# The mLSTM output gate's projection, moved from the input projection into the prompt recurrence

### What does this kernel compute?

```python
def mlstm_mixer(xn, w_in, b_i, b_f, g_head, w_out, c0, n0, m0):
    q, k, v, o, ig, fg = jnp.split(xn @ w_in, ...)      # widths 512, 512, 1024, 1024, 8, 8; D_MODEL = 1024
    ...
    (c, n, m), h = lax.scan(mlstm_chunk, (c0, n0, m0), (qc, kc, vc, li, lf))
    h = h * lax.rsqrt(jnp.mean(h * h, axis=-1, keepdims=True) + EPS)
    h = h.reshape(bsz, t, A_V_WIDTH) * g_head
    h = (h * jax.nn.sigmoid(o)).astype(xn.dtype)
    return h @ w_out, c, n, m
```

### Which lines change?

The 2 output-gate blocks leave `w_in`, which keeps 4. A new `OutGate` makes the same columns in 4 blocks of 256, 36 tiles, each in two runs of 12 matmuls; 4 runs stand ahead of the recurrence and the other 68 at the beginnings of its 32 units. Its weights lie over x in SBUF, so x is loaded a second time behind the last product, and the first block of `w_out` waits for that. The sigmoid becomes a tanh and a scaled sum. The gate takes two PSUM banks, for which the scores keep one buffer instead of two; the loops over chunks are written out.

```diff
-    def __init__(self, s):
-        self.xth, self.xtl = s.sb("xth", [P, KC, T_ALL], fp32r), s.sb("xtl", [P, KC, T_ALL], fp32r)
-        self.gate_raw = s.sb("gate_raw", [P, KC, 2 * A_H])
-        self.gate_w = [s.sb(f"gate_w{i}", [P, KC, 2 * A_H], fp32r) for i in range(2)]
-        self.raw_b, self.raw_a = s.sb("raw_b", [P, 2 * D]), s.sb("raw_a", [P, 2 * D])
+    def __init__(self, s, xth, xtl, low, gate_w):
+        self.xth, self.xtl = xth, xtl
+        ends = list(accumulate((0, 2 * D, D, Linear.BANKS * CB, KC * 2 * A_H)))
+        self.raw_b, self.gain, self.wide, gate_raw = (low[:, a:b] for a, b in zip(ends, ends[1:]))
+        self.gate_raw, self.gate_w = gate_raw.rearrange("p (k n) -> p k n", k=KC), gate_w
+        self.raw_a = s.sb("raw_a", [P, 2 * D])
         pairs = [[s.sb(f"w{i}{part}", [P, KC * CB], fp32r) for part in "hl"] for i in range(2)]
         self.w = [(h[:, :], l[:, :]) for h, l in pairs]
-        self.wide, self.gain = s.sb("wide", [P, Linear.BANKS * CB]), s.sb("gain", [P, D])
         self.bank = [s.ps(f"bank{i}", [P, CB]) for i in range(8)]
...
+        if self.late:
+            self.late.early_sp(sp)
...
+            self.late.early_pool(pool)
...
                 if mode == "residual":
                     dve.wait_ge(self.psum_ready, u + 1)
+                    if self.x_again and b == 0:
+                        dve.wait_ge(self.g.x_loaded[t], 32)
                     xs = self.g.x[:, t, bl * CB:(bl + 1) * CB]
                     dve.tensor_tensor(xs, self.y[k][:, :], xs, ALU.add).then_inc(self.psum_used, 1)
...
+class OutGate:
+    W = CB // 2
+    BLOCKS = A_H * A_V // W
+    PARTS = 2
+    HALF = KC // PARTS
+    TILES = BLOCKS * NT
+    RUNS = TILES * PARTS
+    BANKS = 2
+    SLOTS = 3
+    EARLY = 4
+
+    def __init__(self, g, s, xth, xtl, w, target, x_read):
+        self.g, self.xth, self.xtl, self.target, self.x_read = g, xth, xtl, target, x_read
+        self.wv = w.rearrange("(k p) n -> p k n", p=P)
+        x, n = g.x[:, :, :].rearrange("p t d -> p (t d)"), KC * self.W
+        self.wh, self.wl = g.gate_high, g.gate_low
+        self.raw = x[:, 4 * n:4 * n + self.HALF * self.W].rearrange("p (k n) -> p k n", k=self.HALF)
+        names = ("loaded", "high", "split", "psum_ready", "psum_used", "halved")
+        self.loaded, self.high_sem, self.split_done, self.psum_ready, self.psum_used, self.halved = (s.sem(f"og_{n}") for n in names)
+        self.stored = [s.sem(f"og_stored{i}") for i in range(self.SLOTS)]
+
+    def place(self, s, banks):
+
+        self.bank = banks
+        self.stage = s.sb("og_stage", [P, self.SLOTS, self.W])
+        self.half = s.sb("og_half", [P, 1])
+
+    def to(self, u):
+        return self.bank[u % self.BANKS][:, 0:self.W]
+
+    def load(self, sp, p):
+        b, part = divmod(p, self.PARTS)
+        if p:
+            sp.wait_ge(self.split_done, p)
+        else:
+            sp.wait_ge(*self.x_read)
+        sp.dma_start(self.raw, self.wv[:, part * self.HALF:(part + 1) * self.HALF, b * self.W:(b + 1) * self.W]).then_inc(self.loaded, 16)
+
+    def split(self, pool, p):
+        b, part = divmod(p, self.PARTS)
+        ks = slice(part * self.HALF, (part + 1) * self.HALF)
+        if b >= 2 and part == 0:
+            pool.wait_ge(self.psum_ready, (b - 1) * NT)
+        pool.wait_ge(self.loaded, 16 * (p + 1))
+        round_high(pool, self.g, self.wh[b % 2][:, ks], self.raw).then_inc(self.high_sem, 1)
+        pool.wait_ge(self.high_sem, p + 1)
+        pool.tensor_tensor(self.wl[b % 2][:, ks], self.raw, f32(self.wh[b % 2][:, ks]), ALU.subtract).then_inc(self.split_done, 1)
+
+    def early_sp(self, sp):
+        for p in range(self.EARLY + 1):
+            self.load(sp, p)
+
+    def early_pool(self, pool):
+        for p in range(self.EARLY):
+            self.split(pool, p)
+
+    def products(self, pe, r):
+
+        u, part = divmod(r, self.PARTS)
+        b, tile = divmod(u, NT)
+        if part == 0 and u >= self.BANKS:
+            pe.wait_ge(self.psum_used, u - self.BANKS + 1)
+        if tile == 0:
+            pe.wait_ge(self.split_done, self.PARTS * b + part + 1)
+        xs = slice(tile * P, (tile + 1) * P)
+        for k in range(part * self.HALF, (part + 1) * self.HALF):
+            pe.matmul(self.to(u), self.xth[:, k, xs], self.wh[b % 2][:, k], start=(k == 0), stop=False)
+            pe.matmul(self.to(u), self.xth[:, k, xs], self.wl[b % 2][:, k], start=False, stop=False)
+            ins = pe.matmul(self.to(u), self.xtl[:, k, xs], self.wh[b % 2][:, k], start=False, stop=(k == KC - 1))
+        if part == self.PARTS - 1:
+            ins.then_inc(self.psum_ready, 1)
+
+    def store(self, act, u):
+
+        k = u % self.SLOTS
+        act.wait_ge(self.psum_ready, u + 1)
+        if u >= self.SLOTS:
+            act.wait_ge(self.stored[k], u // self.SLOTS * 16)
+        act.activation(self.stage[:, k, :], self.to(u), ACT.Tanh, scale=0.5).then_inc(self.psum_used, 1)
+        act.wait_ge(self.psum_used, u + 1)
+        act.activation(self.stage[:, k, :], self.stage[:, k, :], ACT.Identity, scale=0.5, bias=self.half[:, :]).then_inc(self.halved, 1)
+        act.wait_ge(self.halved, u + 1)
+        act.dma_start(self.target(u // NT, u % NT, self.W), self.stage[:, k, :]).then_inc(self.stored[k], 16)
+
+    def all_stored(self, act):
+        for k in range(self.SLOTS):
+            act.wait_ge(self.stored[k], self.TILES // self.SLOTS * 16)
...
-        psc, pn = [s.ps(f'scores{n}', [P, 2, CB]) for n in range(2)], s.ps('num_p', [P, 2, CB])
+        psc, pn = s.ps('scores', [P, 2, CB]), s.ps('num_p', [P, 2, CB])
         pc, pt = (s.ps('state', [P, CB]), s.ps('turn', [P, 4, P]))
-        final_t, final_c, final_s, made = (s.sem(n) for n in ('final_t', 'final_c', 'final_s', 'made'))
-        LINKS = 4
+        final_t, final_c, final_s, made, made_half = (s.sem(n) for n in ('final_t', 'final_c', 'final_s', 'made', 'made_half'))
+        gate.place(s, [s.ps(f'gate{n}', [P, CB]) for n in range(2)])
+        UNITS = N_C * A_PAIRS
+        AHEAD = 4
         PARTS = 3
         QUARTER = P // 4
         ct = s.sb('ct', [P, A_PAIRS, V1])
-        cfin, nfin = (s.sb('cfin', [P, A_PAIRS, P]), s.sb('nfin', [A_PAIRS, P]))
+        cfin, nfin = arg[:, :, 0, :], arg[0:A_PAIRS, 0, 1, :]
         mask = g.mask_kq
+        GATE_LOADS, GATE_SPLITS = {3: 5, 4: 6, 6: 7}, {2: 4, 3: 5, 5: 6, 6: 7}
 
         def tile(i):
             return i
 
-        def chunks(engine, body, chain=None):
-            run(engine, N_C // SLOTS, lambda i: [body(SLOTS * i + slot, slot) for slot in range(SLOTS)], chain, peel_last=True, per=SLOTS * LINKS)
+        def chunks(body):
+            for i in range(N_C):
+                body(i, i % SLOTS)
+
+        def runs_by(unit):
+
+            return AHEAD + (gate.RUNS - AHEAD) * unit // UNITS
...
+                    if i in GATE_LOADS:
+                        gate.load(sp, GATE_LOADS[i])
+                chunks(load)
                 wait(sp, final_c, 5)
                 for j in range(A_PAIRS):
                     sp.dma_start(c_out[0, 0, 2 * j:2 * j + 2].rearrange('h v d -> v h d'), cfin[:, j, :].rearrange('v (h d) -> v h d', h=2)).then_inc(final_s, 16)
                 sp.dma_start(n_out.rearrange('a b (j h) d -> (a b j) (h d)', j=A_PAIRS), nfin[:, :]).then_inc(final_s, 16)
+                wait(sp, gate.psum_ready, gate.TILES)
+                for t in range(NT):
+                    sp.dma_start(g.x[:, t, :], g.x_tile(t)).then_inc(g.x_loaded[t], 16)
...
+                    if i in GATE_SPLITS:
+                        gate.split(pool, GATE_SPLITS[i])
...
-                    if j >= 2 or not below(i, 1):
-                        pe.wait_ge(st_done, u - 1)
+                    if j or not below(i, 1):
+                        pe.wait_ge(st_done, u)
                     for e in range(2):
                         es = slice(e * A_QK, (e + 1) * A_QK)
-                        ins = pe.matmul(psc[j % 2][:, e, 0:P], kt[es, slot, j, :], qt[es, slot, j, :], start=True, stop=True)
+                        ins = pe.matmul(psc[:, e, 0:P], kt[es, slot, j, :], qt[es, slot, j, :], start=True, stop=True)
                     ins.then_inc(score_ready, 1)
...
+                        for r in range(runs_by(unit(i, j)), runs_by(unit(i, j) + 1)):
+                            gate.products(pe, r)
                         if j and exists(i + 1):
                             turn(i + 1, 1 - slot, j - 1)
                         ni, nslot, nj = ahead(i, slot, j, 1)
                         if exists(ni):
                             scores(ni, nslot, nj)
                         numerator(i, slot, j)
+                for r in range(AHEAD):
+                    gate.products(pe, r)
                 for part in range(PARTS):
                     turn(0, 0, part)
                 scores(0, 0, 0)
-                chunks(pe, chunk)
+                chunks(chunk)
...
```

(63 more changed lines are left out.)

### What did one profiled run look like?

The page is one execution under the profiler, slowest core; times in us unless marked ns, Lnnn a source line. Parts: engine busy times, 40 slices in busy tenths (PEclk is TensorE's granted clock), DMA queues, the critical chain, the costliest instruction groups (busy, mean ns, idle before and its releaser), DMA issues. The chain is left out here.

```text
span 3434.2 us, 43265 instructions
## 1 busy us (share of the span) xinstructions
PE 3187.3 (93%) x17202; PEld 2740.8 (80%) x17202; DVE 1215.8 (35%) x1952; ACT 596.7 (17%) x1204; POOL 1200.0 (35%) x683
## 2 busy tenths in 40 slices
PE   7999775999999999989999869997699999999999
PEld 6788554799999999967788746665489999999998
DVE  3110456633232323346144065533343233222323
ACT  3111221210000000021121134443212000000000
POOL 4330234432333332324244046661242333343330
PEclk9999668999999999999999969999899999999999
DMA  4321535211111111112222133317531111111111
GB/s 136 106 78 55 153 94 159 80 37 38 38 60 46 39 37 37 43 39 89 74 94 86 50 102 89 92 38 281 198 129 37 37 37 37 46 52 49 37 37 55
DMA packets 186788, 259.18 MB, mean 75 GB/s; under 512 B 34292, under 2 KB 124248, under 8 KB 186664
## 3 DMA queue, kind: packets, MB, share of 16 engines
q1 hardware_dynamic: 154648, 190.60, 18.2%
q10 hardware_dynamic: 30096, 61.62, 5.0%
q0 software_dynamic: 1920, 5.24, 0.4%
HBM read 198.95 MB, written 50.48 MB: 73 GB/s over the span
## 5 line engine op out<-in xcount | busy, mean ns | idle before, releaser
L858 PE MATMUL A_bank<-A_xth,A_w 128*128 128x384 f32 x1056 | 353.0, 334 | 0.0
L858 PE MATMUL B_bank<-B_xth,B_w 128*128 128x384 f32 x1056 | 353.0, 334 | 0.0
L860 PE MATMUL B_bank<-B_xtl,B_w 128*128 128x384 f32 x1056 | 352.9, 334 | 0.0
L860 PE MATMUL A_bank<-A_xtl,A_w 128*128 128x384 f32 x1056 | 352.9, 334 | 0.0
L859 PE MATMUL B_bank<-B_xth,B_w 128*128 128x384 f32 x1056 | 352.8, 334 | 0.0
L859 PE MATMUL A_bank<-A_xth,A_w 128*128 128x384 f32 x1056 | 352.8, 334 | 0.0
L61 POOL TENSOR_TENSOR A_w1h<-A_raw_a,g_one 128x1024 fp32r<-128x1024 f32 (+1 forms) x43 | 102.6, 2387 | 552.4 <-PE A_bank L886 323.4
L642 PE MATMUL A_bank<-A_w1h,A_xth 128*128 128x512 f32 x576 | 225.4, 391 | 0.0
L644 PE MATMUL A_bank<-A_w1h,A_xtl 128*128 128x512 f32 x576 | 224.2, 389 | 0.0
L643 PE MATMUL A_bank<-A_w1l,A_xth 128*128 128x512 f32 x576 | 224.1, 389 | 0.0
L958 DVE TENSOR_TENSOR g_x<-B_bank,g_x 128x512 f32<-128x512 f32 x198 | 136.8, 691 | 209.8 <-PE B_bank L886 209.8
(11 more groups left out here) (444 smaller groups left out, 6568.3 us busy)
## 6 DMA issues: line engine op xcount, KB each, us to landing
frun_v<-in_cache_v_dram SPq DMA_DIRECT2D x8, 2048.0 KB, 8.8
qkvo<-A_wide ACTq DMA_DIRECT2D x54, 256.0 KB, 2.0
A_raw_a<-in_w_in_a_dram SPq DMA_DIRECT2D x24, 512.0 KB, 3.7
A_raw_b<-in_w_gu_dram SPq DMA_DIRECT2D x11, 1024.0 KB
A_raw_a<-in_w_down_dram SPq DMA_DIRECT2D x11, 1024.0 KB, 4.8
B_raw_b<-in_w_gu_dram SPq DMA_DIRECT2D x11, 1024.0 KB
B_raw_a<-in_w_down_dram SPq DMA_DIRECT2D x11, 1024.0 KB, 4.9
A_raw_a<-in_w_gu_dram SPq DMA_DIRECT2D x10, 1024.0 KB
```

Of the source, the lines that this page charges most:

```text
L858: pe.matmul(banks[j][:, :], h[:, f, k], xth[:, k, self.thirds[j]], start=(k == 0), stop=False)
L860: ins = pe.matmul(banks[j][:, :], h[:, f, k], xtl[:, k, self.thirds[j]], start=False, stop=(k == KC - 1))
```

### How fast was the old version?

| | before |
|---|---|
| median of 3 runs | 3442.1 us (3431.62 to 3444.08) |
| profiled execution | 3435.71 us, its span 3434.2 us |
| TensorE busy | 3187.3 us (93%) in 17202 matmuls |
| TensorE weight loads | 2740.8 us (80%) |
| VectorE, ScalarE, GpSimd busy | 1215.8, 596.7, 1200.0 us |
| mean granted clock of TensorE | 0.952 |
| DMA | 259.18 MB, 75 GB/s on average |

### What happened to the run time?

Change in run time: -0.84%.

The changed kernel takes 3409.33 us (median of 4 runs, 3408.33 to 3413.22) against 3440.29 us of before (median of 4); the ratio is 0.9916, with a 95% interval of 0.9895 to 0.9936. It is 0.84% faster, 31 us by the medians. The profiled execution is the slowest of the 4, 3413.22 us with a span of 3411.7 us. TensorE's mean granted clock went from 0.952 to 0.962.

A forecast was written before the change was run, and what follows sets the result against it. TensorE was taken to bound the projection that the change cuts. 180 us against 232 us gains 52 us; less 14 us for reloading x, 38 us off about 3440 us: predicted 3404 us, range 3375 to 3445.

The forecast's parts named there:

- the mechanism: In the recurrence, dense products should hold TensorE's clock up and, at unit beginnings, cover waits for VectorE and ScalarE.
- The projection: Projection on TensorE: two blocks leaving it free 432 matmuls of 512 columns at 222 ns, 96 us.
- The price of a 256-column product: Products put into the recurrence: 118 ns each, taken from a transpose with its own weight load; 864 cost 102 us.
- The outcome that the forecast held against itself: Recurrence: clock stays at 0.50, products about 190 ns, 164 us, beside 126 us own work; ends near 3500 us; no separate chance.
- The recurrence's stretch: Products, own matmuls and gaps take 180 us against 232 us for projection blocks plus recurrence before: 52 us gained.
- 8 us of gaps: Recurrence with products: 8 us allowed for gaps within the 180 us.
- The 70 us: Recurrence's own matmuls: 63 us at full clock if all but some 10 of 136 us is half-clock issue; 70 allowed.
- What x gives back: Boundary to the next part: reloading x, 4.7 MB at 268 GB/s, takes 18 us ahead of its first loads; 14 us lost.

### Why was the prediction right?

The forecast was 3404 us, 38 us faster; measured were 3409.33 us, 31 us faster. The direction and the mechanism hold, and the terms stood as follows.

**The main cause.** The output gate's matmuls, set between the recurrence's small ones at the beginnings of its 32 units (one chunk of 128 tokens and one pair of heads each), keep TensorE at its upper clock where the recurrence alone spends most of its time at 1.2 GHz. With the same matmuls all issued ahead of the recurrence, with their weight loads and stores, and all else of the change as it is, the kernel took 3449.23 us, 40 us more. In that trace the recurrence ran at a mean granted clock of 0.58 with 120.3 us busy; with the products between its units the whole stretch ran at 0.96. From the end of the projection to the end of the recurrence the two take 238.3 us and 198.0 us; of these 40.3 us, 39.5 us are busy time of TensorE and 0.8 us idle time. Waits have their part in it all the same: with the products ahead, the recurrence started at the upper clock, ran into waits (1.68 us busy in 4 us), and the clock fell behind them. The products fill that time.

The Trainium skill, TensorE: Matmul & The Clock Gate, "What's actually happening", says that the lower clock is the default and that activity releases it, and "HAM oscillation — how this bites in real kernels" that waits between bursts bring it back. For the fall the trace agrees: 1.00 while the products run back to back, 0.65 and then 0.50 behind a stretch with 1.68 us busy in 4 us. The 20 us at 0.50 that follow, with TensorE busy throughout, these sentences do not explain.

Against the kernel before, less waiting counts too. There the recurrence's stretch of 140.6 us has 113.4 us busy and 27.2 us idle. Of the 38.2 us by which projection blocks and recurrence together became shorter, 23.2 us are busy time (95.6 + 113.4 - 185.8) and 15.0 us idle time (27.2 - 12.2). That the products at the beginnings of units would also cover waits was forecast; 7.6 us of the idle time were the wait for the recurrence's first load, 12.9 us waits for ScalarE's copies of the numerators, and both are gone.

**The projection.** Two blocks less were forecast to free 96 us; the projection ends 95.6 us earlier.

**The price of a 256-column product.** It was an open term: with 222 ns for a matmul of 512 columns, half of that if streaming rules, up to 190 ns if the weight load does. The forecast took 118 ns, worked out from the first block as the price of a transpose with a weight load of its own, by a share of 76.5 matmuls and 25.5 transposes in 20 us (the trace has 78 and 24, which makes 111 ns). Issued back to back at full clock the products take 117 ns (171 in 20 us); all 864 ahead of the recurrence took 104.9 us, with some 5 us at the lower clock at their beginning, against 102 us forecast. The records of the weight loads last 189 ns each there, longer than the spacing, so they overlap and their length is no price; whether streaming or the weight load sets the 117 ns is not shown. The outcome that the forecast held against itself, products at 190 ns and a clock that stays at 0.50, did not come. (It was put near 3500 us; with the 14 us for x, left out there, the same sum gives 3514 us.)

The Trainium skill, same page, "Back-to-back issue gap", gives N / 2.4 + 2.5 for the isolated spacing in ns, 109 ns at 256 columns, and some 131 ns at 512 columns for a sustained stream with weight loads. The measured 117 ns is a little above the first; the 222 ns at 512 columns are far above the second.

**The recurrence's stretch: the term that was mis-sized.** The forecast put 102 us of products, 70 us for the recurrence's own matmuls at full clock and 8 us of gaps at 180 us, against 232 us for the two projection blocks and the recurrence of before: 52 us gained. Measured are 198.0 us against 236.2 us (95.6 + 140.6): 38.2 us gained. At full clock the matmuls cost nearly what was forecast: in five stretches of 20 us that TensorE fills at clock 1.00 (280 us to 320 us, 380 us to 440 us) it issues 911, or 109.8 ns each, which makes an estimate of 176 us for all 1603, against 172 us. The 185.8 us that were busy are some 10 us more: clock that was not held. Idle time was 12.2 us and not 8 us. The clock fell behind the boundary, with a wait of 4.1 us, and in three places where ScalarE was late in emptying one of the gate's two PSUM banks (waits of 1.5, 1.7 and 2.5 us, the first of them behind two waits of 0.8 us); there the product spacing rises to 213 ns. The first matmuls of the change show it (start us, us, engine, line, op):

```profile
253.78 0.28 PE L829 MATMUL mprompt_gate<-g_og_w,AX_xth 128*128 128x256 f32 x1
253.90 0.28 PE L830 MATMUL mprompt_gate<-g_og_w,AX_xth 128*128 128x256 f32 x1
254.02 0.28 PE L831 MATMUL mprompt_gate<-g_og_w,AX_xtl 128*128 128x256 f32 x1
...
255.09 0.41 PE L831 MATMUL mprompt_gate<-g_og_w,AX_xtl 128*128 128x256 f32 x1
255.31 0.41 PE L829 MATMUL mprompt_gate<-g_og_w,AX_xth 128*128 128x256 f32 x1
255.52 0.41 PE L830 MATMUL mprompt_gate<-g_og_w,AX_xth 128*128 128x256 f32 x1
```

The 70 us came out right by luck. The forecast took all but 10 us of the recurrence of before as issue at half clock; its trace has 27.2 us idle, and the 113.4 us busy fall in a stretch with a mean granted clock of 0.61. At the upper clock 44 of these matmuls took 4 us, 91 ns each, which makes an estimate of 67 us for all 739.

**What x gives back.** 14 us were forecast to be lost because x is loaded again ahead of the first load of the next part, the recurrence of the running streams. The boundary grew by 13.9 us, but only 10.3 us of it are that wait (8.3 us to 18.6 us); nearly all the rest, 3.8 us, is a longer wait for the last stores of the recurrence (5.3 us to 9.1 us), which the forecast did not have. That the sum agrees is luck. The forecast let x move at 268 GB/s; in the stretches of 2 us from 464 us to 474 us 401 to 422 GB/s were moved. With x loaded behind that load the wait was 9.3 us and the kernel took 3401.28 us, 8 us less than the change. The Trainium skill, DMA: Bandwidth & Descriptors, "Queues, rings and completion order", says that each DMA engine consumes the descriptors of a queue in ring order. The landing time of the load, 9.7 us behind x and 4.2 us ahead of it, agrees.

The longer wait for the last stores was not tried by a run of its own, but the traces show where it begins. VectorE makes the recurrence's last result only when the result before it is stored, in the same buffer. After the change ScalarE makes the last two gate tiles first and issues the store of that earlier result at 449.17 us, 2.7 us behind the end of the last state matmul; in the kernel before it was issued at 483.83 us, 0.5 us ahead of that end. With all products ahead of the recurrence, and so no gate tiles at its end, the wait was 5.8 us.

**What was not the cause.** Written-out loops and the single score buffer alone left the time as it was (3438.1 us, ratio 0.9993).

How far fewer products between the units would hold the clock was not tried. The profiled executions differ by 22.5 us and the medians by 31 us; the profiled one of after is the slowest of its four, and no stage was found for the rest. So the forecast of 38 us stands nearer to the medians than to what the traces account for, 24.3 us up to the running streams' first matmul (38.2 - 13.9).

### What carries over to other kernels?

A stage of small matmuls with waits can sit at half clock while its busy share reads 100%. Here, dense work that had to be done anyway was worth 40 us more between the steps of such a stage than ahead of it, and 39.5 us of that were busy time at a higher granted clock, not idle time filled. Price such work by the spacing of matmuls in a stretch without idle time, since mean durations and weight-load records overlap. A load that only makes up for reused memory belongs behind the loads that an engine waits for: here that gave 8 us.

### What was not expected of the hardware?

A full busy share did not bring the upper clock back for 20 us and more: with the products ahead, TensorE was busy without a gap from 368 us to 388 us in the recurrence's small matmuls, all at 0.50, and was at 1.00 only from 392 us, with the same kind of matmuls. In the kernel before it was busy without a gap from 368 us to 400 us, all at 0.50 (24 or 25 matmuls in 4 us), then at 1.00 from 404 us to 412 us (42 and 45 in 4 us), until it waited and was at 0.50 again (stretch, us, TensorE busy, granted clock, DMA share, GB/s):

```profile
396.00:400.00 4.00, 4.00 (x25) 0.50 1.01 311
...
408.00:412.00 4.00, 4.00 (x45) 1.00 0.45 138
412.00:416.00 4.00, 0.46 (x5) 0.78 0.82 292
```

What brings the clock up there is not shown. And the clock fell behind short gaps: behind the gap of 4.1 us at the boundary the first products ran at the upper clock for about 1 us, then at the lower one until 257.7 us; behind a single wait of 1.7 us at 324.9 us they ran at the upper one for 1.2 us, then at 213 ns each.
